# Query weights in nine buffers, the direct scores' biases in the score stage, and silu(c) made twice

## The edit

The raw query weights get nine buffers, of which tiles from 18 on use four. Transfers of them are issued at steps 6 to 9 and 12 to 15 of the second key pass and behind it; four semaphores count their landings. The ALiBi table and key tile 1 are fetched at steps 4 and 5 of that pass, key tile 0, the key weights (wk) and the first gate weights (wg) at other steps of the query projection, and the mask table of the direct scores (keys_ahead) at query step 29, into the place of silu(c). bias_direct and its scaling on GpSimd move from the query projection and the time behind it into the first three score units (kind "b" of UNIT_WORK), three maps to a unit, and the exps with them. silu(c), now overwritten, is fetched as c again and made anew as the value stage begins, where the silu of the gate is now made too. The row norms of the keys are spread three steps later. The two semaphores of each reciprocal root on GpSimd become one that is counted twice (cut here); it changes no work.

```diff
@@ -45,7 +45,9 @@
...
-WQ_SLOTS = 4
+WQ_SLOTS = 9
+WQ_LATE = 4
@@ -54,11 +56,12 @@
...
-UNIT_WORK = (("s", 0), ("g", 0), ("q", 0), ("e", 0), ("s", 1), ("s", 2), ("g", 1), ("h", 0), ("q", 1), ("v", 0), ("l", 0), ("g", 2), ("e", 1), ("s", 3), ("s", 4),
-             ("g", 3), ("q", 2), ("c", 0), ("g", 4), ("e", 2), ("s", 5), ("s", 6), ("h", 1), ("g", 5), ("q", 3), ("l", 1), ("v", 1), ("g", 6), ("e", 3), ("s", 7), ("c", 1), ("g", 7))
+UNIT_WORK = (("s", 0), ("g", 0), ("b", 0), ("q", 0), ("s", 1), ("s", 2), ("e", 0), ("g", 1), ("b", 1), ("h", 0), ("q", 1), ("v", 0), ("l", 0), ("g", 2), ("e", 1), ("s", 3), ("s", 4),
+             ("g", 3), ("b", 2), ("q", 2), ("c", 0), ("g", 4), ("e", 2), ("s", 5), ("s", 6), ("h", 1), ("g", 5), ("q", 3), ("l", 1), ("v", 1), ("g", 6), ("s", 7), ("c", 1), ("g", 7))
 
 SUM_AT = 1
-SPREAD_AT = (5, 7)
+SPREAD_AT = (8, 10)
+DIAG_AT = 6
 TURN_Q_AT = KT + 2
 DIRECT_AT = {KT + 5 + 2 * j: j for j in range(6)}
 
@@ -189,7 +192,7 @@
...
-    ahead = at("keys_ahead", 16, [P, S])
+    ahead = at("keys_ahead", 198, [P, S])
@@ -200,7 +203,7 @@
...
-    wq_raw = [at(f"wq_raw{i}", 154 - 4 * i, [P, HALF]) for i in range(WQ_SLOTS)]
+    wq_raw = [at(f"wq_raw{i}", kb, [P, HALF]) for i, kb in enumerate((154, 150, 146, 142, 130, 126, 122, 118, 114))]
@@ -244,7 +247,7 @@
...
-    wq_loaded = [sem(f"wq_loaded{i}") for i in range(WQ_SLOTS)]
+    wq_loaded = [sem(f"wq_loaded{i}") for i in range(4)]
@@ -358,6 +361,14 @@
...
+
+    def wq_slot(e):
+
+        return e % WQ_SLOTS if e < WQ_TURN else (e - WQ_TURN) % WQ_LATE
+
+    def wq_last(e):
+
+        return max(i for i in range(e) if wq_slot(i) == wq_slot(e))
@@ -381,8 +392,8 @@
...
-            elif kind == "e" and u < 2:
-                yield kind, 4 * u + i
@@ -420,10 +431,12 @@
...
                 if e < WQ_SLOTS:
 
-                    sp.wait_ge(h_lo_ready, KT + e + 2)
-                else:
-                    sp.wait_ge(wq_lo_ready, e - WQ_SLOTS + 1)
-                sp.dma_start(wq_raw[e % WQ_SLOTS][:], w_q[e // KT, e % KT]).then_inc(wq_loaded[e % WQ_SLOTS], 16)
+                    sp.wait_ge(h_lo_ready, KT + (e + 1 if e < 4 else e + 3) + 1)
+                else:
+                    sp.wait_ge(wq_lo_ready, wq_last(e) + 1)
+                if e >= 4:
+                    sp.wait_ge(wq_loaded[e % 4], 16 * (e // 4))
+                sp.dma_start(wq_raw[wq_slot(e)][:], w_q[e // KT, e % KT]).then_inc(wq_loaded[e % 4], 16)
@@ -440,7 +453,7 @@
...
-                    sp.wait_ge(d_biased, MAPS)
+                    sp.wait_ge(k_done, MAPS)
@@ -516,20 +529,26 @@
             for k in range(KT):
                 load_ada(KT + k)
                 load_wkd(KT + k)
-                if 7 <= k < 7 + WQ_SLOTS:
-                    load_wq(k - 7)
-            wait_k_step(sp, KSTEPS - 1)
-            sp.dma_start(ahead[:], ahead_in).then_inc(ahead_loaded, 16)
+                if k == 4:
+                    sp.dma_start(alibi[:], alibi_in).then_inc(alibi_loaded, 16)
+                if k == 5:
+                    load_xs(1)
+                if 6 <= k < 10:
+                    load_wq(k - 6)
+                if k >= 12:
+                    load_wq(k - 8)
+            load_wq(8)
             for e in range(WQ_SLOTS, KSTEPS):
                 load_wq(e)
-                if e in (10, 12):
-                    load_xs((e - 10) // 2)
-                if e == 14:
-                    sp.dma_start(alibi[:], alibi_in).then_inc(alibi_loaded, 16)
-                if e in (16, 19, 28, 30):
-                    load_wk((16, 19, 28, 30).index(e))
-                if e in (22, 24, 26):
-                    load_wg((e - 22) // 2)
+                if e == 13:
+                    load_xs(0)
+                if e in (16, 18, 21, 23):
+                    load_wk((16, 18, 21, 23).index(e))
+                if e in (25, 26, 27):
+                    load_wg(e - 25)
+                if e == 29:
+                    sp.wait_ge(mod_dotted, KSTEPS)
+                    sp.dma_start(ahead[:], ahead_in).then_inc(ahead_loaded, 16)
             load_xs(2)
@@ -555,6 +574,9 @@
...
+            sp.wait_ge(wg_lo_ready, G_STEPS)
+            sp.wait_ge(mod_dotted, KSTEPS)
+            sp.dma_start(c_row[:], c_in.broadcast_to((P, D))).then_inc(c_loaded, 16)
@@ -616,14 +638,14 @@
...
-                act.wait_ge(wq_loaded[e % WQ_SLOTS], 16 * (e // WQ_SLOTS + 1))
+                act.wait_ge(wq_loaded[e % 4], 16 * (e // 4 + 1))
...
                     wait_q_step(act, e - 3)
-                nc.scalar.activation(wq[e % 3][0][:], wq_raw[e % WQ_SLOTS][:], ACT.Copy).then_inc(wq_hi_ready, 1)
@@ -830,7 +852,10 @@
...
-                if d == 3:
+                if d == 0:
+
+                    act.wait_ge(c_loaded, 32)
+                    nc.scalar.activation(c_row[:], c_row[:], ACT.Silu).then_inc(c_act_ready, 1)
@@ -1077,8 +1102,6 @@
...
-                if e - 2 in DIRECT_AT:
-                    bias_direct(DIRECT_AT[e - 2])
@@ -1090,12 +1113,12 @@
...
-            for m in range(5, MAPS):
-                bias_direct(m)
...
 
             def gate_dot(d):
+                if d == 0:
+                    dve.wait_ge(c_act_ready, 2)
@@ -1126,6 +1149,8 @@
...
+                    elif kind == "b":
+                        bias_direct(n)
@@ -1246,21 +1271,20 @@
...
-            rsqrt_mean(own_rstd[:], own_ssq[:], D, own_ms, own_rstd_ready)
+            rsqrt_mean(own_rstd[:], own_ssq[:], D, own_rstd_ready)
             pool.wait_ge(subln_loaded, 16)
             nc.gpsimd.tensor_scalar(subln[:], subln[:], 1.0 - LAM_INIT, 0.0, ALU.mult, ALU.add).then_inc(subln_scaled, 1)
 
             pool.wait_ge(key_ssq_ready, 1)
-            rsqrt_mean(key_rstd[:], key_ssq[:], D, key_ms, key_rstd_ready)
+            rsqrt_mean(key_rstd[:], key_ssq[:], D, key_rstd_ready)
...
+                        scale_max(n)
                     elif kind == "v":
```

More of the change, by code:

```diff
@@ L47 @@
 WK_SLOTS = 4
-WQ_SLOTS = 4
+WQ_SLOTS = 9
+WQ_LATE = 4
+WQ_TURN = 2 * WQ_SLOTS
 XS_SLOTS = 4
@@ L256, in build_program @@
     ones_set, subln_scaled = sem("ones_set"), sem("subln_scaled")
-    own_ssq_ready, own_ms, own_rstd_ready, own_scaled = sem("own_ssq_ready"), sem("own_ms"), sem("own_rstd_ready"), sem("own_scaled")
+    own_ssq_ready, own_rstd_ready, own_scaled = sem("own_ssq_ready"), sem("own_rstd_ready"), sem("own_scaled")
     own_T_ps, own_T_ready, c_ps, c_act_ready = sem("own_T_ps"), sem("own_T_ready"), sem("c_ps"), sem("c_act_ready")
@@ L263, in build_program @@
     sq_ready, sq_added, key_ssq_ps = sem("sq_ready"), sem("sq_added"), sem("key_ssq_ps")
-    key_ssq_ready, key_ms, key_rstd_ready, diag_ready, rstd_ps, rstd_row_ready = sem("key_ssq_ready"), sem("key_ms"), sem("key_rstd_ready"), sem("diag_ready"), sem("rstd_ps"), sem("rstd_row_ready")
+    key_ssq_ready, key_rstd_ready, diag_ready, rstd_ps, rstd_row_ready = sem("key_ssq_ready"), sem("key_rstd_ready"), sem("diag_ready"), sem("rstd_ps"), sem("rstd_row_ready")
     q_by_act, q_by_dve, qT_ps, qT_by_act, qT_by_dve = sem("q_by_act"), sem("q_by_dve"), sem("qT_ps"), sem("qT_by_act"), sem("qT_by_dve")
@@ L280, in build_program @@
     shift_lam_ready, gate_dotted = sem("shift_lam_ready"), sem("gate_dotted")
-    o_ssq_ready, o_ms, o_rstd_ready, og_ready = sem("o_ssq_ready"), sem("o_ms"), sem("o_rstd_ready"), sem("og_ready")
+    o_ssq_ready, o_rstd_ready, og_ready = sem("o_ssq_ready"), sem("o_rstd_ready"), sem("og_ready")
     ogT_ps, ogT_hi_ready, ogT_lo_ready = sem("ogT_ps"), sem("ogT_hi_ready"), sem("ogT_lo_ready")
     gate_cols_ready, gate_diag_ready, gate_row_ps, gate_row_ready = sem("gate_cols_ready"), sem("gate_diag_ready"), sem("gate_row_ps"), sem("gate_row_ready")
-    y_gated, z_ready, z_ssq_ready, z_sum_ready, z_ms, z_rstd_ready, z_gained, z_last_ready, z_normed, z_normed_by_act = sem("y_gated"), sem("z_ready"), sem("z_ssq_ready"), sem("z_sum_ready"), sem("z_ms"), sem("z_rstd_ready"), sem("z_gained"), sem("z_last_ready"), sem("z_normed"), sem("z_normed_by_act")
+    y_gated, z_ready, z_ssq_ready, z_sum_ready, z_rstd_ready, z_gained, z_last_ready, z_normed, z_normed_by_act = sem("y_gated"), sem("z_ready"), sem("z_ssq_ready"), sem("z_sum_ready"), sem("z_rstd_ready"), sem("z_gained"), sem("z_last_ready"), sem("z_normed"), sem("z_normed_by_act")
     def tile_ps(i, width):
@@ L383, in in_unit @@
                 yield kind, 2 * (u + 1) + i
-            elif kind == "e" and u < 2:
-                yield kind, 4 * u + i
+            elif kind in "be" and 3 * u + i < MAPS:
+                yield kind, 3 * u + i
             elif kind == "v" and 1 <= u < 3:
@@ L625, in split_wq_hi @@
                     wait_q_step(act, e - 3)
-                nc.scalar.activation(wq[e % 3][0][:], wq_raw[e % WQ_SLOTS][:], ACT.Copy).then_inc(wq_hi_ready, 1)
+                nc.scalar.activation(wq[e % 3][0][:], wq_raw[wq_slot(e)][:], ACT.Copy).then_inc(wq_hi_ready, 1)
             def exp_map(m):
@@ L867, in _ @@
```

(28 more changed lines are left out.)

## What the kernel has to compute

```python
    c_act = jax.nn.silu(c)
    mod = c_act @ ada_w + ada_b
    shift, scale, gate = jnp.split(mod, 3, axis=-1)
    h = rmsnorm(x, norm_g) * (1.0 + scale) + shift
    # diff_attention: 8 heads, two softmax maps each, dk = 128, dv = 256
    q, k, v, g = split(h @ w_in)                 # each [1024, 2048]
    lam = exp(sum(lam_q1 * lam_k1)) - exp(sum(lam_q2 * lam_k2)) + lam_init
    s = q k^T / sqrt(dk) - slope(head) * (q_pos - key_pos), -inf ahead of the query
    p = softmax(s);  attn = p[map 0] - lam * p[map 1];  o = attn @ v
    o = rmsnorm(o, subln_g) * (1 - lam_init) * silu(g)
    x = x + gate * (o @ w_out)
    return rmsnorm(x, final_g)
```

## Where the time went without the edit

| what | value |
|---|---|
| time, median of 3 runs | 733.67 us (724.36 to 744.36) |
| profiled execution | 724.42 us; its slowest core's span 722.6 us |
| spans of the 8 cores | 711.4 to 722.6 us |
| TensorE busy | 661.3 us (92%) |
| VectorE busy | 564.7 us (78%) |
| ScalarE busy | 354.6 us (49%) |
| DMA | 165.74 MB, mean 229 GB/s over the span |
| chain that ended last, by engine | PE 59%, DMA 17%, VectorE 16%, ScalarE 3% |

### Its profile

The page is one execution under the profiler, slowest core; times in us unless marked ns, Lnnn a source line. Parts: engine busy times, 40 slices in busy tenths (PEclk is TensorE's granted clock), DMA queues, the critical chain, the costliest instruction groups (busy, mean ns, idle before and its releaser), DMA issues.

```text
span 722.6 us, 8832 instructions; the slowest of 8 cores (711.4 to 722.6 us)
## 1 busy us (share of the span) xinstructions
PE 661.3 (92%) x3356; PEld 555.7 (77%) x3356; DVE 564.7 (78%) x624; ACT 354.6 (49%) x444; POOL 124.2 (17%) x64
## 2 busy tenths in 40 slices
PE   5799999999987888899989999997999999988993
PEld 3578777888865654798879899886999999986783
DVE  3698888999974577897799787764789777797975
ACT  2534345554454542465424443463675555545762
POOL 0100000000013011412461220110222233415002
PEclk9999999999999899999999999998999999997998
DMA  8999997998059881554754553546698988859871
GB/s 224 297 326 333 332 333 246 278 327 271 30 173 291 306 266 54 190 163 146 208 198 135 171 207 101 191 173 213 193 317 297 290 280 273 288 180 288 262 264 59
DMA packets 41228, 165.74 MB, mean 229 GB/s; under 512 B 4833, under 2 KB 5089, under 8 KB 30561
## 3 DMA queue, kind: packets, MB, share of 16 engines
q1 hardware_dynamic: 41186, 165.18, 71.1%
HBM read 164.11 MB, written 1.05 MB: 229 GB/s over the span
## 4 chain that ended last, share of the span: by engine, by line
PE 59%; DMA 17%; DVE 16%; ACT 3%; issue 2%; POOL 2%; SPq 1%; ACTq 0%; POOLq 0%; DVEq 0%
PE psA L1450 13%; PE psA L1308 8%; PE psA L1385 8%; PE psB L1308 8%; PE psA L1552 6%; PE psB L1532 5%; DMA ada<-ada_T 5%; DMA wq_raw<-w_q 4%; DMA wg_raw<-w_g 4%; PE psB L1413 4%; DMA lam_rows<-lam_in 2%; PE psB L1369 2%; PE psA L1326 2%; DVE wg_lo L877 2%; DVE wq_lo L877 2%
## 5 line engine op out<-in xcount | busy, mean ns | idle before, releaser
L652 ACT ACTIVATE wg_hi<-wg_raw 128x512 fp32r<-128x512 f32 x64 | 40.2, 629 | 89.0 <-PE psB L1413 59.5
L1024 DVE SCALAR_TENSOR_TENSOR ada<-ada,c_row 128x2048 f32<-128x2048 f32 x32 | 73.2, 2287 | 4.3 <-DMA ada<-ada_T 4.2
L877 DVE TENSOR_TENSOR wv_lo<-wv_raw,wv_hi 128x2048 fp32r<-128x2048 f32 x24 | 65.9, 2745 | 11.6 <-ACT wv_hi L691 11.6
L877 DVE TENSOR_TENSOR wg_lo<-wg_raw,wg_hi 128x512 fp32r<-128x512 f32 x64 | 62.0, 972 | 13.5 <-ACT wg_hi L652 13.3
L1244 POOL TENSOR_TENSOR x_cols_raw<-x_cols_raw,key_rstd 128x1024 f32<-128x1024 f32 x16 | 40.1, 2509 | 161.9 <-DMA x_cols_raw<-x_cols 161.9
L1450 PE MATMUL psA<-attn_T_hi,x_cols_hi 128*128 128x512 f32 x192 | 66.6, 347 | 1.2 <-DVE attn_T_lo L877 1.2
L1450 PE MATMUL psA<-attn_T_lo,x_cols_hi 128*128 128x512 f32 x192 | 67.2, 350 | 0.0
L1450 PE MATMUL psA<-attn_T_hi,x_cols_lo 128*128 128x512 f32 x192 | 67.1, 349 | 0.0
L1385 PE MATMUL psA<-hT_hi,q_tilde_hi 128*128 128x384 f32 (+5 forms) x192 | 56.0, 345 | 3.8 <-DVE scores L979 3.6
L1385 PE MATMUL psA<-hT_lo,q_tilde_hi 128*128 128x384 f32 (+5 forms) x192 | 55.1, 341 | 0.0
L1385 PE MATMUL psA<-hT_hi,q_tilde_lo 128*128 128x384 f32 (+5 forms) x192 | 55.0, 340 | 0.0
(11 more groups left out here) (180 smaller groups left out, 1695.9 us busy)
## 6 DMA issues: line engine op xcount, KB each, us to landing
ada<-ada_T SPq DMA_DIRECT2D x32, 1024.0 KB, 15.4
wv_raw<-w_vo SPq DMA_DIRECT2D x32, 1024.0 KB, 7.2
wq_raw<-w_q SPq DMA_DIRECT2D x32, 512.0 KB, 6.7
wg_raw<-w_g SPq DMA_DIRECT2D x64, 256.0 KB, 3.8
ada_gate<-ada_T SPq DMA_DIRECT2D x16, 1024.0 KB, 6.7
xT<-x_T SPq DMA_DIRECT2D x16, 512.0 KB, 15.7
wkd_raw<-w_kd SPq DMA_DIRECT2D x32, 256.0 KB, 12.4
wk<-w_k SPq DMA_DIRECT2D x16, 512.0 KB, 6.2
```

Source lines behind the costliest of these rows:

```text
L652: nc.scalar.activation(wg[e % 2][0][:], wg_raw[e % 3][:], ACT.Copy).then_inc(wg_hi_ready, 1)
L877: nc.vector.tensor_tensor(to, full, hi.bitcast(F32), ALU.subtract).then_inc(ready, 1)
L1024: nc.vector.scalar_tensor_tensor(out=ada[n % 4][:], in0=ada[n % 4][:], scalar=1.0, in1=c_row[:], op0=ALU.mult, op1=ALU.mult, accum_out=mod ...
```

## A guess before measuring

DMA was taken to bound the query projection, then TensorE once fed. 14 + 3 - 3 - 1 = 13 us off gives 720 from the 733.7 median, 711 from the profiled 724.4; predicted 717 us, range 706 to 729.

## On the chip

New time over old: 1.0091, so slower.

The kernel became slower by 0.9%: 733.5 us median, from 726.7 us before in the same comparison; the ratio is 1.0091, with a 95% interval of 1.0063 to 1.0119. Some executions of either kernel lay far above the rest (up to 800.6 us) and are left out of the ratio. The profiled execution took 733.45 us; its slowest core spans 731.7 us. The page of before is of core 6, so core 6 of the kernel after (724.1 us) is read beside it; it leaves the key passes at 203.9 us, the other at 202.7 us.

What follows compares the result with a forecast made beforehand.

Steps and rivals of the forecast that it cites:

- The second key pass has room for the transfers: Late in the second key pass: DMA share is 0.64, so five more weights, the ALiBi table and one key tile fit.
- the rival with a stall there: Second key pass: added transfers delay what it needs, TensorE stalls, and a VectorE-bound score stage ends at 736 us; no own chance.
- The query projection, 48.5 us for 21 steps, falls to 34 and gives back 14 us: Query projection, 203 to 252 us: fed by DMA; with fewer transfers left TensorE becomes the limit, giving back 14 us.
- the 34 us charged for a TensorE at full pace: Query projection: 21 steps at 1.5 us each when fed, and 3 us of small products, 34 us.
- The 8.69 us ahead of the fifth step: Query projection before step 4: TensorE was said to wait 8.69 us for a query weight.
- 252.17 us: Query projection: said to be when step 21 starts in the kernel before, 48.5 us for 21 steps.
- The direct scores' loop has no bias in it: Direct scores after the projection: a loop of 5.8 us for two steps holds no bias, so moving biases gains nothing.
- The three biases behind that loop bring 3 us: After the direct scores' loop: taking out three biases of 1.14 us each gains 3 us in all.
- Three more biases a unit don't fit on VectorE, 3 us over the units: First three score units: VectorE already works 19.6 of 22 us in the first; 3.6 more do not fit, costing 3 us.
- The silu of c and that of the gate cost 1 us: Value stage opening: silu of c fills ScalarE's pause of some 3 us, the gate's silu comes early; cost 1 us.

## Looking back

### Why the prediction was wrong

The prediction was 717 us with a range of 706 to 729 and a gain of 1.8%; the kernel took 733.5 us and was 0.9% slower than the kernel before in the same comparison (726.7 us).

**The main cause.** The change put GpSimd's scaling of the direct maps' row extremes into the score units' work list, the second of them ahead of the scaling of the next unit's key tile. GpSimd then waits for VectorE's second bias, only then scales the tile (2.4 us), ScalarE waits up to 4.6 us for that tile with the folded queries and gate weights in its queue behind it, and TensorE waits 3.5, 6.0 and 3.6 us in score units 0, 1 and 2. Those three units took 82.4 us in place of 72.0 (medians over the cores), which is more than the 7.7 us that the query projection gained. Shown by one edit: with the key tile taken first in GpSimd's queue and nothing else touched, the three units took 70.3 us and the kernel went from 1.0091 to 0.9924 of the kernel before. These medians make 2.7 of the 6.6 us that the ratio gives; the slowest core counts, and on single cores the three units took up to 87.9 us (74.5 before). The rest, as 1.1 us ahead of the projection and 1.0 in the value stage, isn't tied to a cause.

**The second key pass has room for the transfers: right.** Its DMA share went from 0.64 to 0.91 and TensorE stayed at 30 of 30 us. The median core reached the first query step at 203.9 us (202.8 before), and at 201.4 in two other kernels with the same transfers, so the rival with a stall there did not come.

**The query projection, 48.5 us for 21 steps, falls to 34 and gives back 14 us: right in kind, too large.** Its first 22 steps fell from 50.5 to 42.8 us on the median core, 7.7 us, and from 53.7 to 42.9 on the core of the page, 10.8: the sum was read from a core that gained more than most. Weights no longer bound them: the wait of ScalarE for them on the core of the page fell from 15.8 us to nothing up to step 21. But the 34 us charged for a TensorE at full pace (36 us for 22 steps) left out what VectorE and ScalarE need between the steps. With GpSimd's scaling of the first two key tiles cut short the 22 steps took 39.5 us, so 3.3 us of the shortfall were that clash. Of the 3.5 us left over 36, TensorE's waits for weight splits are 2.3 on the core of the page; they were read in the trace, not tried one by one, and the rest stays open. Two readings behind the 14 us were wrong too. The 8.69 us ahead of the fifth step are the length of the transfer in the chain, not a wait of TensorE, which waited 3.4 us there. And 252.17 us is where the 21st step starts, with 20 steps and 49.5 us ahead of it.

The Trainium skill (SBUF — State Buffer, Who interferes with whom) says that VectorE's tensor_tensor with both inputs in SBUF contends with a GpSimd operation that reads SBUF, and that the later one is fully blocked until the first ends. By that rule the second of two splits would end about its own 1.2 us behind GpSimd's second scaling (227.13 us and 3.37 long), at some 231.7 us. The trace agrees: the two splits took 5.91 us from 225.68, to 231.59, where 1.2 us is the length of one alone.

**The direct scores' loop has no bias in it, so nothing is gained there: right.** Query steps 22 to 31 took 27.9 us before, after, and with the biases put back.

**The three biases behind that loop bring 3 us: about 2, and nothing on balance.** The first score began 11.0 us after the last query step either way; what they cost lay in score unit 0, which took 25.4 us with the biases in their old place and 23.3 us with them moved and the key tile first. In the kernel after, the new wait hid it.

**Three more biases a unit don't fit on VectorE, 3 us over the units: the step that failed.** The term for the score units was 3 us and measured 10.4, and the engine that it named was not the one that cost them. With the wait on GpSimd gone, score units 0 to 3 took 96.3 us with all eight biases in them and 96.0 us with none: unit 0 was 2.1 us shorter, unit 1 1.6 longer and unit 3 0.8 longer. So a price on VectorE of some 2.4 us may be real (VectorE was busy 21.5 of 22.5 us in unit 1), but it isn't separated from the spread of the cores (22.5 to 26.6 us for that unit). And with the biases cut to an eighth of their columns but the order of GpSimd's queue kept, units 0 to 2 still took 79.2 us. What the diff had moved in GpSimd's program, a scaling of 0.19 us, wasn't followed at all.

**The silu of c and that of the gate cost 1 us: not contradicted.** The value stage took 158.6 us, from 157.6, and 156.6 with both silus in their old place; the cores of one run differ by more.

### What to carry to other kernels

When work moves into a stage, walk every engine's queue there, the idle ones first: a 0.2 us instruction that waits for another engine delays all that is written behind it. Put what only needs fetched data (a scaling of a fetched tile) ahead of what waits for a product of the same stage. When a starved stage is fed, its new time is the pace of the whole loop with its side work, not that of the engine that used to wait.

### What the runs showed that was not expected

A pause of TensorE cost more than itself: behind the 6 us wait in score unit 1 three gate matmuls took 1.65 us in place of 0.69, and the next 18 score matmuls 4.27 us, which had taken 2.82 us at that place of a unit in the kernel before: 2.4 us on top. The Trainium skill (TensorE: Matmul & The Clock Gate, Part 1) says that an idle TensorE falls back to a slower clock, and the trace agrees, with a granted clock of 0.76 over those 14 us.

With the key tile first, VectorE was busy 21.5 of 22.5 us in score unit 1 and TensorE waited 0.2 us; in the kernel after it was busy 22.1 of 30.4 us in the same unit and TensorE stood still for 6 us. The busy share of VectorE didn't tell whether it was the limit, and GpSimd, whose queue held that unit, was busy 7.9 of those 30.4 us.
